# A hybrid attention and MLP layer: the first MLP product with its weights as the stationary side

## The diff under test

In the chunks 1 to 15 of FF1 the sides are exchanged: a 128 x 128 block of weights is stationary, and tokens are the moving side. Three things go with it.

1. x1's high and low parts now lie side by side in one tile, `x1T[P, KT, 2, SEQ]`. One matmul with a block of `w_hi` moves 512 columns (256 tokens of the high part, then 256 of the low part); a second with the same block of `w_lo` moves 256 columns, the high part alone. A unit has 4 blocks x 2 steps x 2 matmuls, which makes 16 matmuls. The result has hidden columns on partitions, and the transposes of these chunks are gone.
2. A chunk's result takes four PSUM banks: in each, columns 0 to 255 hold w_hi·x_hi + w_lo·x_hi and columns 256 to 511 hold w_hi·x_lo. Chunks alternate between the banks 0 to 3 (`low_ps`) and 4 to 7 (`high_ps`). Chunk 0 is computed as before in `low_ps`, and its eight transposes stay, in chunk 1. FF2 now accumulates in `scores_ps`, which is a part of `high_ps`.
3. Behind a chunk ScalarE copies the 256-to-511 halves to the tile `hidden` (`copy_low_part`), VectorE adds the other halves, then does relu and square in one instruction (`square_hidden`), ScalarE rounds (`round_hidden`) and VectorE takes the low part (`split_hidden`).

The core of the diff:

```diff
-    x1T_hi = at("x1T_hi", [P, KT, SEQ], F32R, X0)
-    x1T_lo = at("x1T_lo", [P, KT, SEQ], F32R, X0 + 16 * KB)
+    x1T = at("x1T", [P, KT, 2, SEQ], F32R, X0)
+    x1T_hi, x1T_lo = x1T[:, :, 0, :], x1T[:, :, 1, :]
...
+    low_ps, high_ps = bank("low_ps", 0, 2 * TT), bank("high_ps", 4, 2 * TT)
...
+        def hidden_unit(i, k, banks):
+            if k == 0:
+                if isinstance(i, int) and i == 1:
+                    pe.wait_ge(relu_done, TT)
+                elif isinstance(i, int) and i == 2:
+                    pe.wait_ge(hid_split, 1)
+                else:
+                    pe.wait_ge(hid_summed, i - 2)
+            pe.wait_ge(w_split, UPH * i + (U_FF1 + k + 1))
+            slot = k % SLOTS
+            for b in range(TPC):
+                for kk in range(KU):
+                    t = KU * k + kk
+                    cols = slice(kk * NC + b * P, kk * NC + (b + 1) * P)
+                    def of_hi():
+                        return pe.matmul(banks[:, b, :], w_hi[:, slot, cols],
+                                         x1T[:, t, :, :].rearrange("p h t -> p (h t)"),
+                                         start=(t == 0), stop=(t == KT - 1))
+                    def of_lo():
+                        return pe.matmul(banks[:, b, 0:SEQ], w_lo[:, slot, cols], x1T[:, t, 0, :],
+                                         start=False, stop=False)
+                    if t == 0:
+                        of_hi()
+                        of_lo()
+                    else:
+                        of_lo()
+                        ins = of_hi()
+            ins.then_inc(w_used, 1)
...
-        with pe.Fori(1, CHUNKS_FF) as i:
+        for k in range(UPH):
+            hidden_unit(1, k, low_ps)
+            if k == 1:
+                turn_hidden()
+        for k in range(UPH):
+            hidden_unit(2, k, high_ps)
+        with pe.Fori(1, CHUNKS_FF // 2 - 1) as j:
             for k in range(UPH):
-                ff1_unit(i, k)
-                if k == 1:
-                    turn_hidden(i - 1)
+                hidden_unit(2 * j + 1, k, low_ps)
+            for k in range(UPH):
+                hidden_unit(2 * j + 2, k, high_ps)
+        for k in range(UPH):
+            hidden_unit(CHUNKS_FF - 1, k, low_ps)
...
         for k in range(UPF):
             if KU * k == EARLY:
                 pe.wait_ge(hid_split, CHUNKS_FF)
             ff2_unit(0, k)
-            if k == 1:
-                turn_hidden(CHUNKS_FF - 1)
...
+        def copy_low_part(i, banks):
+            act.wait_ge(w_used, UPH * i + (U_FF1 + UPH))
+            act.wait_ge(hid_split, i)
+            act.activation(hidden[:, :, :], banks[:, :, SEQ:2 * SEQ], ACT.Copy).then_inc(
+                hid_copied, 1)
...
+        def square_hidden(i, banks):
+            dve.wait_ge(hid_copied, i)
+            dve.tensor_tensor(hidden[:, :, :], banks[:, :, 0:SEQ], hidden[:, :, :],
+                              ALU.add).then_inc(hid_summed, 1)
+            dve.wait_ge(hid_summed, i)
+            dve.scalar_tensor_tensor(out=hidden[:, :, :], in0=hidden[:, :, :], scalar=0.0,
+                                     in1=hidden[:, :, :], op0=ALU.max,
+                                     op1=ALU.mult).then_inc(hid_squared, 1)
```

More of the change, by code:

```diff
@@ L117, in hybrid_layer @@
     relu = at("relu", [P, TT, NC], F32, 48 * KB)
+    hidden = at("hidden", [P, TPC, SEQ], F32, 48 * KB)
     small = at("small", [P, 256], F32, 52 * KB)
@@ L533, in tensor_program, with first_ff1_unit, turn_hidden @@
                    {when: lambda i=i: transpose_piece(i) for when, i in after.items()})
-        def ff1_unit(i, k, tts=(0, 1), home=None):
+        def first_ff1_unit(k, tts=(0, 1)):
             def free(tt):
[L539 to L547, removed]
+                pe.wait_ge(y1_summed, TT * CHUNKS - TT + tt + 1)
             for tt in tts:
                 pe.wait_ge(turn_split, UPH + PIECES.index((tt, KU * k // TPC)) + 1)
-            ff1_unit(0, k, tts, (side_hi, side_lo, k) if k < SLOTS else None)
-        def turn_hidden(i):
-            pe.wait_ge(hid_squared, i + 1)
+            products(U_FF1 + k, k, lambda t: x1T_hi[:, t, :], lambda t: x1T_lo[:, t, :], acc_ps, NC,
+                     KT, free, ff1_done, tts, home=(side_hi, side_lo, k) if k < SLOTS else None)
+        def turn_hidden():
+            pe.wait_ge(hid_squared, 1)
             dst = scores_ps.rearrange("p b n -> p (b n)")
@@ L791, in scalar_program, with relu_first @@
             round_piece(i)
[L793 to L802, removed]
+        def relu_first(tt):
+            if tt == 0:
+                act.wait_ge(ff1_done, 1)
+            else:
+                act.wait_ge(w_used, U_FF1 + UPH)
+            act.activation(relu[:, tt, :], acc_ps[:, tt, :], ACT.Relu).then_inc(relu_done, 1)
@@ new lines, in round_first_hidden @@
+        def round_first_hidden():
+            act.wait_ge(hid_turned, 1)
+            act.activation(hidT_hi[:, 0:TPC, :].rearrange("p k t -> p (k t)"),
+                           scores_ps.rearrange("p b n -> p (b n)"), ACT.Copy).then_inc(hid_rounded, 1)
+        def copy_low_part(i, banks):
[3 more added lines that the diff above has]
+                hid_copied, 1)
@@ L804, in round_hidden @@
         def round_hidden(i, last=False):
-            act.wait_ge(hid_turned, i + 1)
+            act.wait_ge(hid_squared, i + 1)
             dst = late_hi if last else hidT_hi[:, bass.ds(i * TPC, TPC), :]
             act.activation(dst.rearrange("p k t -> p (k t)"),
-                           scores_ps.rearrange("p b n -> p (b n)"), ACT.Copy).then_inc(hid_rounded, 1)
-        relu_chunk(0, (0,))
+                           hidden.rearrange("p k t -> p (k t)"), ACT.Copy).then_inc(hid_rounded, 1)
@@ L812, in scalar_program, with hidden_chunk @@
+        relu_first(0)
         for k in range(SLOTS, UPH - 1):
             ahead_mlp(U_FF1, k)
-        relu_chunk(0, (1,))
+        relu_first(1)
         ahead_mlp(U_FF1, UPH - 1)
-        with act.Fori(1, CHUNKS_FF) as i:
+        for k in range(UPH):
+            if k == 2:
+                round_first_hidden()
+            ahead_mlp(UPH + U_FF1, k)
+        copy_low_part(1, low_ps)
+        def hidden_chunk(i, banks):
             for k in range(UPH):
-                if k == 2:
+                if k == 1:
@@ L819, in scalar_program @@
                     round_hidden(i - 1)
-                if k == UPH - 1:
-                    relu_chunk(i)
                 ahead_mlp(UPH * i + U_FF1, k)
+            copy_low_part(i, banks)
+        with act.Fori(1, CHUNKS_FF // 2) as j:
+            hidden_chunk(2 * j, high_ps)
+            hidden_chunk(2 * j + 1, low_ps)
         for k in range(SLOTS):
-            if k == 2:
+            if k == 1:
                 round_hidden(CHUNKS_FF - 1, last=True)
@@ L1008, in vector_program, with add_residual @@
         slot(HEADS - 1, 1, 1, 1, 1)
-        def add_residual(n, y, tok_done, end, summed, tts=(0, 1)):
+        def add_residual(n, y, acc, tok_done, end, summed, tts=(0, 1)):
             for tt in tts:
@@ L1134, in vector_program, with square_first, split_first_hidden @@
         split_piece(7)
-        def square_hidden(i):
-            dve.wait_ge(relu_done, TT * i + TT)
+        def square_first():
+            dve.wait_ge(relu_done, TT)
             dve.tensor_tensor(relu[:, :, :], relu[:, :, :], relu[:, :, :], ALU.mult).then_inc(
                 hid_squared, 1)
+        def split_first_hidden():
+            dve.wait_ge(hid_rounded, 1)
+            dve.tensor_tensor(hidT_lo[:, 0:TPC, :].rearrange("p k t -> p (k t)"),
+                              scores_ps.rearrange("p b n -> p (b n)"),
+                              hidT_hi[:, 0:TPC, :].rearrange("p k t -> p (k t)").bitcast(F32),
+                              ALU.subtract).then_inc(hid_split, 1)
+        def square_hidden(i, banks):
[6 more added lines that the diff above has]
+                                     op1=ALU.mult).then_inc(hid_squared, 1)
         def split_hidden(i, last=False):
@@ L1145, in split_hidden @@
             dve.tensor_tensor(lo.rearrange("p k t -> p (k t)"),
-                              scores_ps.rearrange("p b n -> p (b n)"),
+                              hidden.rearrange("p k t -> p (k t)"),
                               hi.rearrange("p k t -> p (k t)").bitcast(F32),
@@ L1151, in vector_program, with hidden_chunk @@
             ahead(U_FF1, k)
-        square_hidden(0)
+        square_first()
         dve.wait_ge(spilled, 16 * len(PIECES))
-        with dve.Fori(1, CHUNKS_FF) as i:
+        for k in range(UPH):
+            if k == 2:
+                split_first_hidden()
+            ahead(UPH + U_FF1, k)
+        square_hidden(1, low_ps)
+        def hidden_chunk(i, banks):
             for k in range(UPH):
-                if k == 2:
+                if k == 1:
                     split_hidden(i - 1)
                 ahead(UPH * i + U_FF1, k)
-            square_hidden(i)
+            square_hidden(i, banks)
```

(5 more changed lines are left out.)

28 lines of the change are left out of this document (14 added, 14 removed).

## What the kernel has to compute

```python
attn_out = jnp.einsum('bsc,cd->bsd', mix, w_out[l])
x = layer_norm(DEEPNORM_ALPHA * x + attn_out, ln1_g[l], ln1_b[l])          # x1, 256 x 2048
hdn = jnp.square(jax.nn.relu(jnp.einsum('bsd,df->bsf', x, w_ff1[l])))      # 2048 -> 8192
ff_out = jnp.einsum('bsf,fd->bsd', hdn, w_ff2[l])                          # 8192 -> 2048
x = layer_norm(DEEPNORM_ALPHA * x + ff_out, ln2_g[l], ln2_b[l])
```

## Where the time went without the edit

| | us |
|---|---|
| median of three timed runs | 1136.16 |
| lowest and highest of them | 1135.08, 1137.5 |
| span of the profiled execution, first to last instruction | 1133.4 |
| TensorE busy in it (matmul, weight load) | 1117.9, 972.0 |
| VectorE, ScalarE, GpSimd busy in it | 635.9, 509.2, 25.7 |

### Profiler output for the unedited kernel

One profiled execution on the slowest core, in us unless ns is written; L12 is line 12 of the kernel. 1 busy time (PEld: TensorE's weight loads), 2 busy tenths in 40 slices (PEclk: granted clock), 3 DMA queues, 4 the chain that ended last, 5 costly groups with the idle time before them and its releaser, 6 DMA issues.

```text
span 1133.4 us, 16256 instructions
## 1 busy us (share of the span) xinstructions
PE 1117.9 (99%) x5524; PEld 972.0 (86%) x5524; DVE 635.9 (56%) x722; ACT 509.2 (45%) x691; POOL 25.7 (2%) x53
## 2 busy tenths in 40 slices
PE   8999999999999999999999999999999999999996
PEld 8999999999988878888888888888888888888885
DVE  5666666666656685455555554555445445445446
ACT  4555555444443524444444444444333434333341
POOL 1000000000000020000000000000000000000001
PEclk9999999999999999999999999999999999999998
DMA  9655558555656855666666566657655565666672
GB/s 270 186 155 165 155 167 240 169 170 163 179 191 182 291 165 170 188 186 176 190 187 189 173 190 189 187 178 259 195 194 195 187 199 189 194 194 194 196 261 91
DMA packets 185759, 215.36 MB, mean 190 GB/s; under 512 B 9280, under 2 KB 110016, under 8 KB 185088
## 3 DMA queue, kind: packets, MB, share of 16 engines
q1 hardware_dynamic: 184352, 207.72, 59.7%
q0 software_dynamic: 1376, 7.21, 1.8%
HBM read 210.70 MB, written 4.19 MB: 190 GB/s over the span
## 4 chain that ended last, share of the span: by engine, by line
PE 95%; DVE 2%; DMA 2%; issue 1%; SPq 0%; ACT 0%; POOL 0%; POOLq 0%; DVEq 0%
PE proj_even L364 26%; PE proj_even L368 26%; PE proj_even L366 26%; PE proj_odd L364 4%; PE proj_odd L368 4%; PE proj_odd L366 4%; PE scores_ps L559 1%; PE scores_ps L417 1%; PE out_ps L440 1%; PE turn_ps L407 1%; DMA w_raw<-in_w_in 1%; DMA w_raw<-in_w_out 1%; DMA y<-in_x 0%; PE out_ps L428 0%; DVE w_lo L845 0%
## 5 line engine op out<-in xcount | busy, mean ns | idle before, releaser
L845 DVE TENSOR_TENSOR w_lo<-w_raw,w_hi 128x1024 fp32r<-128x1024 f32 (+1 forms) x408 | 462.7, 1140 | 402.3 <-ACT w_hi L614 401.7
L614 ACT ACTIVATE w_hi<-w_raw 128x1024 fp32r<-128x1024 f32 (+1 forms) x408 | 404.1, 992 | 498.0 <-PE proj_even L368 442.0
L364 PE MATMUL proj_even<-w_hi,x1T_hi 128*128 128x512 f32 x496 | 194.6, 392 | 0.0
L368 PE MATMUL proj_even<-w_hi,x1T_lo 128*128 128x512 f32 x496 | 193.2, 390 | 0.0
L366 PE MATMUL proj_even<-w_lo,x1T_hi 128*128 128x512 f32 x496 | 193.0, 389 | 0.0
L364 PE MATMUL proj_even<-w_hi,hidT_hi 128*128 128x512 f32 x480 | 186.8, 389 | 0.0
L368 PE MATMUL proj_even<-w_hi,hidT_lo 128*128 128x512 f32 x480 | 186.7, 389 | 0.0
L366 PE MATMUL proj_even<-w_lo,hidT_hi 128*128 128x512 f32 x480 | 186.7, 389 | 0.0
L368 PEld LDWEIGHTS proj_even<-w_hi,x1T_lo 128*128 128x128 f32 x496 | 93.1, 188 | 19.6
L366 PEld LDWEIGHTS proj_even<-w_lo,x1T_hi 128*128 128x128 f32 x496 | 93.2, 188 | 18.9
L364 PEld LDWEIGHTS proj_even<-w_hi,x1T_hi 128*128 128x128 f32 x496 | 93.1, 188 | 18.7
(11 more groups left out here) (144 smaller groups left out, 986.4 us busy)
## 6 DMA issues: line engine op xcount, KB each, us to landing
w_raw<-in_w_ff SPq DMA_DIRECT2D x252, 512.0 KB, 3.6
w_raw<-in_w_in SPq DMA_DIRECT2D x256, 192.0 KB, 2.8
w_raw<-in_w_out SPq DMA_DIRECT2D x32, 512.0 KB, 4.8
y<-in_x SPq DMA_DIRECT2D x8, 256.0 KB, 5.6
side_raw<-in_w_ff SPq DMA_DIRECT2D x4, 512.0 KB, 8.4
ln_spill<-y POOLq DMA_DIRECT2D x8, 256.0 KB, 2.8
y<-ln_spill POOLq DMA_DIRECT2D x1, 2048.0 KB, 10.2
ln_gb<-in_ln_g POOLq DMA_DIRECT2D x1, 1024.0 KB, 6.1
```

The source lines that it names most:

```text
L364: pe.matmul(acc[:, tt, 0:cols], hi[:, toks], right_hi[:, slot, w], start=(t == 0), stop=False)
L368: ins = pe.matmul(acc[:, tt, 0:cols], lo[:, toks], right_hi[:, slot, w], start=False, stop=(t == kts - 1))
L614: act.activation(w_hi[:, slot, 0:cols], w_raw[:, slot, 0:cols], ACT.Copy).then_inc(w_rounded, units)
L845: dve.tensor_tensor(w_lo[:, slot, 0:cols], w_raw[:, slot, 0:cols], w_hi[:, slot, 0:cols].bitcast(F32), ALU.subtract).then_inc(w_split, units)
```

## A guess before measuring

The prediction took TensorE's instructions to bound the kernel: added matmuls +6.1 us, transposes removed -13.6, new wait at chunk 1 +0.97, together -6.5, so 1136.16 becomes 1129.7 us. The range was 1121 to 1138 us.

## On the chip

Faster: a run takes 0.52% less time than it did.

The changed kernel takes 1129.72 us (median of four runs, 1128.95 to 1131.32), beside 1136.01 us for the kernel before. The ratio is 0.9948, with a 95% interval from 0.9936 to 0.996, which is a gain of 4.5 to 7.3 us. The profiled execution took 1129.92 us with a span of 1128.1 us, so 1.8 us lie around the span.

The account below looks back on a forecast made before the run.

Parts of the forecast that it names:

- the other engines are covered: In FF1, ScalarE and VectorE finish each next unit before TensorE needs it, with 4.9 us of cover, at no cost.
- The price of a 256-column matmul: In FF1's chunks 1 to 15, 0.1197 us each, from a straight line through the 384- and 512-column periods.
- The bound above, 0.131: Highest period for a 256-column matmul in FF1, if its load needs another 0.011 us of the fixed cost.
- the rival that ends on the slower side: FF1's 256-column matmuls do not quite hide their loads: 0.131 us each, adding 10.8 us, 1140.5 us in total; 13%.
- A pair above 0.353: Sign of a wrong prediction: a 512- and a 256-column matmul in FF1 together above 0.353 us; 0.346 was expected.
- What covers a load: On TensorE, a load of weights needs about 0.11 to 0.12 us of cover; a 256-column matmul gives 0.120.
- The transposes: Fifteen of 16 groups of eight in FF1 and FF2 go, at 0.907 us each: -13.61 us.
- The wait at chunk 1: Chunk 1's first matmul must wait for both relus of chunk 0: +0.97 us, bounds 0.8 and 1.2.
- the forecast's 22.168: Length in us of an FF1 chunk's 64 matmuls of 512 and 64 of 256 columns, against 21.760 for its matmuls before.
- The 2.8 us that the prediction carried around the span: Difference between the profiled span, 1133.4 us, and the median, 1136.16 us, of the kernel before, taken as unchanged.
- its 6.5 us: Total gain forecast for the whole kernel, taking the median from 1136.16 to 1129.7 us, 0.57% faster.

Follow-up runs that it names:

- chain_3: Changed kernel with three more VectorE instructions of 1024 columns between each chunk's sum and square, lengthening that chain by 3.75 us; 1129.83 us.
- chain_6: Changed kernel with six more VectorE instructions between each chunk's sum and square, lengthening that chain by 7.5 us; 1185.98 us.
- hi_256: Changed kernel with each 512-column matmul split into two of 256 columns, so all matmuls of chunks 1 to 15 have 256; 1142.8 us.
- lo_128: Changed kernel with each 256-column matmul split into two of 128 columns; 1235.76 us.
- one_turn: Kernel before the change with one transpose left of each group of eight, so the hidden layer is wrong; 1123.42 us.
- turns_back: Changed kernel with a group of eight transposes, read by nothing, put back in chunks 2 to 15 and FF2; 1145.43 us.
- banks_first: Changed kernel with chunk 1's first unit reordered: blocks in PSUM banks unused by chunk 0 first, the other two behind the relu waits; 1128.89 us.
- one_set: Changed kernel with one set of four PSUM banks for chunks 1 to 15, each from 2 on waiting for the previous chunk's sum; 1213.49 us.

## Review

### Why the prediction was right

The forecast was 1129.7 us and faster; the time is 1129.72. The mechanism is the one forecast. That the median agrees to 0.02 us is luck, since the terms miss by 0.8 us.

- **TensorE is the bound, and the other engines are covered.** Shown: the window of FF1 is full after too, chain_3 costs nothing, and chain_6 waits where and as long as computed.
- **The price of a 256-column matmul.** Shown by hi_256, 0.1200 against 0.1197. The bound above, 0.131, which was the rival that ends on the slower side, is out. A pair above 0.353 was named as a sign of being wrong: the pairs of chunk 2 lie at 0.3533, but only there, and the cost is 0.39 us in all.
- **What covers a load.** The floor is shown by lo_128: 0.115 for a 128-column matmul, inside the 0.11 to 0.12 that was read from loads behind transposes and attention; that the load is what sets it is argued. The 0.188 us of a load's record is not its cost, since matmuls with such a load come every 0.1200.
- **The transposes.** Shown from both sides, by one_turn (0.109 each) and turns_back (0.89 at the group, 1.02 a chunk). In FF2 the one group gone gave 348.86 - 347.93 = 0.93, against 0.907.
- **The wait at chunk 1.** 0.96 measured, 0.97 predicted, and gone in banks_first.
- **Where the sum was off.** With the wait at chunk 1 left aside, the forecast from the start of chunk 1 to that of FF2 was 6.57 us less (15 x 22.168 with the one group left, 0.907, against 340.0), and 5.75 were measured: 340.03 before, and 769.33 - 435.05 = 334.28 after, counted from where the first matmul of chunk 1 has its weights. The missing 0.8 lies nearly all in the pairs of matmuls. Chunk 2 is 0.42 over the forecast's 22.168, and the 13 chunks behind it 0.03 each, another 0.42. Chunk 1 with its group takes 458.14 - 435.05 = 23.09, 0.02 over the forecast. Why the pairs of chunk 2 are slower stays open.
- **Span and median.** The medians fell by 6.3 us, the spans of the two profiled executions by 5.3. In the traces the change itself is 5.75 + 0.93 - 0.96 = 5.7 us; the 6.3 of the medians has an interval from 4.5 to 7.3, which holds both this and the forecast. Of the 5.7 the spans lack 0.44, because in the changed kernel's profile chunk 1 was due at 434.10 (433.87 + 0.23) and not at 433.66. The change moves nothing there; in the other kernels' profiles that point lies anywhere between 433.5 and 438.7. The 2.8 us that the prediction carried around the span are not one execution's: in every run that lists both, about 1.8 us lie around the span, so the profiled execution of the kernel before took about 1135.2, below its median. The forecast does not hang on this, since its 6.5 us come off the median either way.

### What to carry to other kernels

To price a matmul of a width that a trace does not show, take the periods of two widths that it does show, and draw the line; then look for the shortest period that any load in the trace has kept, and take that as the floor under the line. Exchanging the sides of a product pays where it removes transposes, as long as the narrower of the new matmuls stays above that floor: here 256 columns cost 0.120 us with 0.115 as the floor, and 128 columns cost 0.115 for half the work. And count the waits that the new layout brings with it: the second set of PSUM banks gained nothing over the kernel before, but without it the change would have lost 77 us.

### What the runs showed that was not expected

A wait of TensorE cost more than its length. In one_set the 14 waits of about 3.9 us are some 54 us, and FF1 grew by 417.2 - 334.4 = 82.8; the granted clock of 0.93 over those 417 us is the other 29. In chain_6, with waits of 2.6 us, the clock fell behind eight of fourteen and was 0.96 on average. The wait of about 1 us at chunk 1 of the changed kernel left the clock at 1.00. The expectation for one_set had named the fall as possible without a size, and the one for chain_6 had left it out, which is most of the 17 us by which that run came out above it. And the pace of the pairs was not expected to change: chunk 2 of the changed kernel, and the pairs ahead of each group in turns_back, ran at 0.3533 us a pair in place of 0.3467, at a granted clock of 1.00, and no run shows why.
